# Router products with the weight columns stationary, and rank and total behind the first row tile

## The edit

The router product now takes the 20 weight columns as the stationary operand and moves h through, 512 and 128 tokens at a time, for each k tile as it becomes ready. The result has the 20 logits on the partitions; VectorE copies it to SBUF, and five transposes turn it back. The job "rank" comes directly behind the first row tile and "total" behind that, with the other four row tiles after them; "rank" is written as five products instead of fifteen. "first" waits for the copy of the last row tile.

```diff
--- before.py
+++ after.py
@@ -157,7 +157,8 @@
         out += [Job("out", d + a, [u[a]]) for a in range(2)]
     parts["out"] = out
     before = len(units)
-    parts["sort"] = [Job("rows", i) for i in range(TILES)] + [Job(kind, 0) for kind in ("rank", "total", "first")]
+    parts["sort"] = [Job("rows", 0), Job("rank", 0), Job("total", 0)] + [Job("rows", i) for i in range(1, TILES)]
+    parts["sort"].append(Job("first", 0))
     moe = []
 
     def expert(kind, e):
@@ -406,6 +407,7 @@
         nsq = view(scr, 0, 2, T)
         rs = view(scr, 1280, T)
         xn = view(scr, 1920, 2, T)
+        logits = view(scr, 3200, T)
         lbraw = view(scr, 0, DEPTH, 2 * BW)
         mraw = view(scr, 4096, 2 * LEVELS, HD)
 
@@ -520,6 +522,8 @@
         att_o_full = counted("att_o_full", NAT)
         att_o_out = counted("att_o_out", NAT)
         m_ready = counted("m_ready", KT)
+        logits_full = counted("logits_full", 1)
+        logits_out = counted("logits_out", 1)
         router_full = counted("router_full", 1)
         r_in = counted("r_in", 2)
         r_exp = counted("r_exp", 2)
@@ -794,15 +798,18 @@
                         mm = pe.transpose(dst[:, k * P:(k + 1) * P], h[:, k, j.arg * P:(j.arg + 1) * P], c("ident"))
                 elif j.kind == "rank":
                     pe.wait_ge(group_ready.sem, group_ready.at(l, 1))
-                    for i in range(TILES):
-                        for i2 in range(i + 1):
-                            before = c("tail", 2, P)[:, 1, :] if i2 == i else c("ones")
-                            mm = pe.matmul(dst[:, i * GROUPS:(i + 1) * GROUPS], before, rt[:, 2, i2, :], start=(i2 == 0),
-                                           stop=(i2 == i))
+                    pe.matmul(dst[:, 0:TILES * GROUPS], c("tail", 2, P)[:, 1, :],
+                              rt[:, 2, :, :].rearrange("p i g -> p (i g)"), start=True, stop=False)
+                    for i2 in range(TILES - 1):
+                        after = TILES - 1 - i2
+                        mm = pe.matmul(dst[:, (i2 + 1) * GROUPS:TILES * GROUPS].rearrange("p (i g) -> p i g", g=GROUPS),
+                                       c("ones"), rt[:, 2, i2, :].unsqueeze(1).to_broadcast([P, after, GROUPS]),
+                                       start=False, stop=(after == 1))
                 elif j.kind == "total":
                     for i in range(TILES):
                         mm = pe.matmul(dst[:, 0:GROUPS], c("ones"), rt[:, 2, i, :], start=(i == 0), stop=(i == TILES - 1))
                 elif j.kind == "first":
+                    pe.wait_ge(*out_of(l, n - 1))
                     pe.wait_ge(sel_ready.sem, sel_ready.at(l, 1))
                     for k in range(KT):
                         for i in range(TILES):
@@ -1052,12 +1059,18 @@
                         pv(step)
 
             def router(l):
+                w = pb("wr", KT, 20)
+                for k in range(KT):
+                    pe.wait_ge(h_ready.sem, h_ready.at(l, KT + k + 1))
+                    for b, lo, hi_ in ((4, 0, LAT), (5, LAT, T)):
+                        mm = pe.matmul(ps[0:20, b, 0:hi_ - lo], w[:, k, :], h[:, k, lo:hi_], start=(k == 0),
+                                       stop=(k == KT - 1))
+                mm.then_inc(logits_full.sem, 1)
+                pe.wait_ge(logits_out.sem, logits_out.at(l, 1))
+                alone(pe)
                 for i in range(TILES):
-                    for k in range(KT):
-                        if i == 0:
-                            pe.wait_ge(h_ready.sem, h_ready.at(l, KT + k + 1))
-                        mm = pe.matmul(ps[:, 6, i * 20:(i + 1) * 20], h[:, k, i * P:(i + 1) * P],
-                                       pb("wr", KT, 20)[:, k, :], start=(k == 0), stop=(k == KT - 1))
+                    mm = pe.transpose(ps[:, 4, i * 20:(i + 1) * 20], logits[0:20, i * P:(i + 1) * P],
+                                      c("ident")[0:20, 0:20])
                 mm.then_inc(router_full.sem, 1)
 
             pe.wait_ge(cond_ready, 1)
@@ -1444,10 +1457,11 @@
 
                 og = rt[:, 2, :, :]
                 four = [P, TILES, 4]
-                dve.wait_ge(*full(l, START["sort"] + TILES))
-                dve.tensor_copy(rank[:, :, :], slot(START["sort"] + TILES)[:, 0:TILES * GROUPS].rearrange(
-                    "p (i g) -> p i g", g=GROUPS)).then_inc(*own.tell(*out_at(l, START["sort"] + TILES)))
-                n = START["sort"] + TILES + 1
+                n = job_at("sort", "rank", 0)
+                dve.wait_ge(*full(l, n))
+                dve.tensor_copy(rank[:, :, :], slot(n)[:, 0:TILES * GROUPS].rearrange(
+                    "p (i g) -> p i g", g=GROUPS)).then_inc(*own.tell(*out_at(l, n)))
+                n = job_at("sort", "total", 0)
                 total = slot(n)[:, 0:GROUPS]
                 dve.wait_ge(*full(l, n))
                 dve.tensor_scalar(n_blocks[:, :], total, float(P), 1.0, ALU.is_gt, ALU.add).then_inc(*own.step())
@@ -1777,8 +1791,10 @@
                 gm, gs, m1, m2 = (col(k) for k in range(4))
                 gex, dlt = rt[:, 12, :, :], rt[:, 13, :, 0:1]
                 w1, w2 = rt[:, 10, :, 0:1], rt[:, 10, :, 1:2]
+                dve.wait_ge(logits_full.sem, logits_full.at(l, 1))
+                dve.tensor_copy(logits[0:20, :], banks(4, 2)[0:20, 0:T]).then_inc(*own.tell(logits_out, logits_out.at(l, 1)))
                 dve.wait_ge(router_full.sem, router_full.at(l, 1))
-                dve.tensor_tensor(lt[:, :, :], ps[:, 6, 0:100].rearrange("p (i e) -> p i e", e=20), pb("rb").unsqueeze(1).to_broadcast([P, TILES, 20]), ALU.add).then_inc(*own.step())
+                dve.tensor_tensor(lt[:, :, :], ps[:, 4, 0:100].rearrange("p (i e) -> p i e", e=20), pb("rb").unsqueeze(1).to_broadcast([P, TILES, 20]), ALU.add).then_inc(*own.step())
                 dve.wait_ge(*own.last)
 
                 g4 = lt[:, :, 0:4]
@@ -1929,7 +1945,7 @@
                 pool.wait_ge(cleared, 16 * (NBLK + 1))
                 pool.wait_ge(place_ready.sem, place_ready.at(l, 1))
                 for i in range(TILES):
-                    pool.wait_ge(*out_of(l, START["sort"] + i))
+                    pool.wait_ge(*out_of(l, job_at("sort", "rows", i)))
                     alone(pool)
                     pool.indirect_dma_start(out=all_rows, out_offset=at_place(i), in_=h_rows[:, i, :], in_offset=None)\
                         .then_inc(rows_out.sem, 16)
```

## What the kernel has to compute

```python
def hier_moe(h, w_rg, b_rg, w_re, b_re, w_gate, w_up, w_down):
    g_logits = (h @ w_rg + b_rg).astype(jnp.float32)          # 4 groups
    g_prob = jax.nn.softmax(g_logits, axis=-1)
    g_top_p, g_idx = lax.top_k(g_prob, 1)
    e_logits = (h @ w_re + b_re).astype(jnp.float32).reshape(*h.shape[:-1], N_GROUPS, EXPERTS_PER_GROUP)
    e_sel = jnp.sum(jax.nn.one_hot(g_idx[..., 0], N_GROUPS, dtype=jnp.float32)[..., None] * e_logits, axis=-2)
    e_top, e_idx = lax.top_k(e_sel, TOP_K_INNER)
    w = jax.nn.softmax(e_top, axis=-1) * g_top_p
    ...
    a = jax.nn.silu(jnp.einsum('...d,edf->...ef', h, w_gate)) * jnp.einsum('...d,edf->...ef', h, w_up)
    return jnp.einsum('...ef,efd->...d', a * combine[..., None], w_down)
```

## Baseline

| | before |
|---|---|
| time, median of 3 runs | 2601.32 us (2600.71 to 2601.56) |
| profiled execution, its time | 2601.23 us |
| profiled execution, its span | 2599.6 us |
| PE busy | 2449.6 us (94%) |
| DVE busy | 1078.5 us (41%) |
| ACT busy | 408.0 us (16%) |
| mean granted TensorE clock | 0.967 of full speed |
| router products, L1059, both layers | 160 matmul instructions, 381 ns median |

### One profiled run, no edit

The page is one execution under the profiler, slowest core; times in us unless marked ns, Lnnn a source line. Parts: engine busy times, 40 slices in busy tenths (PEclk is TensorE's granted clock), DMA queues, the critical chain, the costliest instruction groups (busy, mean ns, idle before and its releaser), DMA issues.

```text
span 2599.6 us, 36028 instructions
## 1 busy us (share of the span) xinstructions
PE 2449.6 (94%) x14028; PEld 1737.6 (67%) x14028; DVE 1078.5 (41%) x2233; ACT 408.0 (16%) x700; POOL 265.5 (10%) x415
## 2 busy tenths in 40 slices
PE   6999998999999889999789999899999998999994
PEld 5857775555555678888676666655555557888883
DVE  5657544655553121111165765545655512111112
ACT  2232242000000210000023223300000012000002
POOL 0045231000000010000002532200000001000000
PEclk8999998999999899999999999999999997999997
DMA  7310100333323058888721010023333312888882
GB/s 317 114 33 34 60 23 25 123 144 116 127 106 114 33 200 316 308 312 309 276 107 49 34 43 24 33 97 122 122 114 140 111 65 80 306 310 310 309 308 106
DMA packets 59174, 382.26 MB, mean 147 GB/s; under 512 B 7152, under 2 KB 9632, under 8 KB 18336
## 3 DMA queue, kind: packets, MB, share of 16 engines
q1 hardware_dynamic: 47376, 338.19, 37.1%
q0 software_dynamic: 7872, 30.48, 3.3%
q10 hardware_dynamic: 3792, 11.78, 1.2%
HBM read 363.10 MB, written 21.53 MB: 148 GB/s over the span
## 4 chain that ended last, share of the span: by engine, by line
PE 92%; DVE 3%; issue 2%; ACT 2%; DMA 1%; POOL 0%; DVEq 0%; ACTq 0%; POOLq 0%
PE ps L667 35%; PE ps L821 18%; PE ps L828 9%; PE ps L685 4%; PE ps L713 3%; PE ps L773 3%; PE ps L942 3%; PE ps L659 2%; PE ps L1013 2%; PE ps L856 1%; PE ps L766 1%; PE ps L690 1%; PE ps L1059 1%; PE ps L1027 1%; PE ps L879 1%
## 5 line engine op out<-in xcount | busy, mean ns | idle before, releaser
L667 PE MATMUL ps<-h_sb,ring_sb 128*128 128x512 f32 (+1 forms) x2304 | 639.6, 436 | 0.0
L667 PEld LDWEIGHTS ps<-h_sb,ring_sb 128*128 128x128 f32 x2304 | 354.3, 192 | 276.4 <-issue 276.3
L821 PEld LDWEIGHTS ps<-scr_sb,ring_sb 128*128 128x128 f32 x4096 | 467.3, 192 | 33.4 <-issue 33.4
L821 PE MATMUL ps<-scr_sb,ring_sb 128*128 128x128 f32 x4096 | 467.9, 275 | 3.4 <-ACT scr_sb L1166 3.4
L1507 DVE SCALAR_TENSOR_TENSOR o_sb<-ring_sb,cond_sb,o_sb 128x256 f32<-128x256 f32 x672 | 296.0, 482 | 11.9
L828 PE MATMUL ps<-ring_sb,scr_sb 128*128 128x512 f32 x512 | 231.9, 596 | 1.2 <-DVE scr_sb L1421 1.2
L1433 DVE SCALAR_TENSOR_TENSOR fm_sb<-ps,cs_sb,fm_sb 128x1024 f32 (+1 forms) x48 | 61.6, 1284 | 288.5 <-PE ps L828 288.5
L828 PEld LDWEIGHTS ps<-ring_sb,scr_sb 128*128 128x128 f32 x512 | 92.4, 190 | 95.5 <-issue 93.9
L1160 ACT ACTIVATE scr_sb<-ps 128x640 f32<-128x640 f32 x64 | 45.0, 703 | 684.3 <-PE ps L667 684.3
L667 PE MATMUL ps<-tmr_sb,ring_sb 128*128 128x512 f32 (+1 forms) x512 | 139.5, 435 | 2.2 <-DVE tmr_sb L1412 2.2
L1410 DVE TENSOR_TENSOR scr_sb<-ps,scr_sb 128x640 f32<-128x640 f32 x48 | 39.6, 825 | 225.3 <-PE ps L667 225.3
(11 more groups left out here) (260 smaller groups left out, 2635.4 us busy)
## 6 DMA issues: line engine op xcount, KB each, us to landing
ring_sb<-ws SPq DMA_DIRECT2D x312, 1024.0 KB, 4.9
slot_y<-fm_sb POOLq DMA_DIRECT2D x16, 512.0 KB, 5.8
tmr_sb<-slot_rows POOLq DMA_DIRECT2D x14, 512.0 KB, 4.5
lpa_sb<-lpa ACTq DMA_DIRECT2D x2, 2562.0 KB, 9.1
slot_rows<-zeros POOLq DMA_DIRECT2D x8, 512.0 KB, 8.5
tmr_sb<-wb SPq DMA_DIRECT2D x8, 512.0 KB, 5.7
scr_sb<-wb SPq DMA_DIRECT2D x8, 512.0 KB, 5.9
x_sb<-xT ACTq DMA_DIRECT2D x1, 2560.0 KB, 19.6
```

The source lines that it names most:

```text
L667: mm = pe.matmul(dst[:, lo:hi_], w(k), src(k, lo, hi_), start=(k == 0), stop=(k == n_k - 1))
L821: mm = pe.matmul(dst[:, ft * P:(ft + 1) * P], w[:, k, :], hb[:, k, :], start=(k == 0), stop=(k == KT - 1))
```

## Expected

TensorE was taken to set the end between the last normalised tile and the experts. Saving 15.6 us plus 1.7 us or somewhat more a layer, about 34 us over two layers, gave 2568 us, range 2561 to 2577.

## On the chip

The kernel now needs 1.2% less time.

| | before | after |
|---|---|---|
| time, median | 2601.44 us (2600.71 to 2602.78, 4 runs) | 2569.14 us (2568.61 to 2570.25, 4 runs) |
| ratio to before | 1 | 0.9877, 95% interval 0.9861 to 0.9892 |
| span of the profiled execution | 2599.6 us | 2567.0 us |
| mean granted TensorE clock | 0.967 | 0.977 |
| PE busy | 2449.6 us | 2426.9 us (95%) |

What follows compares the result with a forecast made beforehand.

Steps and rivals of the forecast that it cites:

- The router product nearly keeps pace with h: Router product: at full clock 1.08 us for each k as h arrives, plus 1.7 us allowed for the clock's return.
- Copy and transposes cost 1.65 us: Behind the router product: VectorE copy 0.95 us with hand-overs, five transposes 0.7 us; logits at 897.4 instead of 907.2 us.
- Rank (each token's place in its group) and total (the groups' sizes) in 2.3 to 4.3 us: Ahead of four row tiles: 20 instructions instead of 40, at 0.114 to 0.216 us each, 2.3 to 4.3 us.
- Four row tiles end level with the sorting: Beside 4.5 us of sorting, four row tiles end about level; first block's product starts at 908.5 instead of 924.09 us.
- The block's product at full clock: First block's product behind the row tiles: 80 instructions take 9.2 instead of 10.94 us, 1.7 us a layer or somewhat more.
- The expert loop keeps its length: Expert loop after the stage: it is TensorE's and its length stays unchanged.
- The strongest way to slower: Many waits keep TensorE at 1.2 GHz throughout; router product 17.3 us, some 12 us a layer more, 2625 us; slower 0.01.
- Two layers, about 34 us: Whole kernel: 15.6 us a layer from the earlier start and 1.7 us or somewhat more from the block's product, two layers.
- many waits: Cause given in the slower case for TensorE staying at 1.2 GHz throughout, some 12 us a layer.

## Looking back

### Why the prediction was right in the sum, and where a term of it was off

The prediction said 2568 us; 2569.14 us was measured, against 2601.44 us before. The main cause is the router product (h times the router's 20 weight columns, now with the weights stationary): with it alone in its new form the kernel took 2577.17 us, 24.9 us less than the kernel before, of the 32.3 us that the whole change saved. The other part of the change, rank and total moved ahead of four row tiles, saved 11.3 us when it was made alone. Two things stand behind the router's gain. The product now uses each tile of h as it arrives, and it runs at 2.4 GHz but for some 3 us near its start, where the old one ran at 1.2 GHz from its third tile of h to its end.

How the two share it was measured on kernels that keep h stationary and have the new job order. With the old loops, one token tile after the other, 2590.81 us; with the loops exchanged, so that each tile of h is used as it arrives, 2581.88 us, at a granted clock of 0.50 from less than 2 us after its start to its end; with 120 instead of 20 columns moved by the same 80 instructions, 2566.67 us, the clock back at 1.00 some 5 us after the first product. So the loop order was worth 8.9 us there and the width, by way of the clock, 15.2 us (in the router product itself 6 us a layer, the rest in the jobs that follow at the higher clock). For the changed kernel, whose product moves 512 and 128 columns in 32 instructions, that this split holds too is argued and not measured. In the changed kernel the copy and the five transposes cost 1.45 us a layer of this.

Point by point:

- *The router product nearly keeps pace with h, with 1.7 us lost to the clock.* It did: the product took 10.49 us instead of the 8.69 us of the sum of squares that has the same shape, 1.8 us more, and ended 2.9 us after the last tile of h had come. The pace at full clock, 1.08 us for each tile, was read from the sum of squares, and the return of the clock within 4 us from another stage that multiplies h as it comes after the same pause (0.50, then 0.72, then 1.00). Both carried over.
- *Copy and transposes cost 1.65 us, the logits come 9.8 us sooner.* 0.82 us for the copy and 0.47 us for the transposes, 1.45 us with the hand-overs; the logits came 10.0 us sooner in either layer, counted from the end of the sum of squares.
- *Rank (each token's place in its group) and total (the groups' sizes) in 2.3 to 4.3 us.* 4.2 us, at a granted clock of 0.52: the upper end, since the clock fell again while they ran.
- *Four row tiles end level with the sorting, so that the block's product starts 15.6 us sooner.* This step was mis-sized. The sorting was done at 906.7 us, but the row tiles, begun at 902.3 us at 1.2 GHz, had their last copy at 908.8 us, 6.5 us for the four. Even at full clock they would not have been level with the 4.4 us of the sorting: four times the 1.09 us of eight transposes and a last copy of 1.03 us make 5.4 us, an estimate from the lines of the same trace. Between the logits and the block's product 3.9 us were saved in the first layer and 4.0 in the second, where the prediction had 5.8. The timeline of the changed kernel (start us, us, what, idle before and its releaser) shows the last step of the sorting (L1503), the last copy of a row tile (L1176) and the block's product (L816), which starts behind the copy:

```profile
905.86 0.82 DVE L1503 TENSOR_TENSOR scr_sb<-place_sb,cst_sb 128x640 f32<-128x640 f32 x1
...
907.79 1.02 ACT L1176 ACTIVATE tmr_sb<-ps 128x1024 f32<-128x1024 f32 x1 [0.26 <-PE ps L798]
...
908.87 9.20 PE L816 MATMUL ps<-scr_sb,tmr_sb 128*128 128x128 f32 x80 [1.11 <-ACT tmr_sb L1176]
```

- *The block's product at full clock: 1.7 us a layer or somewhat more.* 1.7 us in the first layer (10.94 to 9.21 us) and 2.9 us in the second (12.10 to 9.21 us). The second layer's size had been read only as "somewhat more"; its 1.2 us go against the 3.7 us that the row tiles cost in both layers.
- *The expert loop keeps its length.* It did, within 1 us: from the start of the experts to the end of the next layer's second sum of squares it was 1205.3 us before and 1206.1 us after.
- *The strongest way to slower, TensorE at 1.2 GHz throughout,* did not come about, but was present in part: rank, total and the first of the row tiles behind them ran largely at 1.2 GHz. In the kernel with the exchanged loops and 120 columns, where rank and total started at full clock, the block's product began 11.4 and 12.5 us after the logits instead of 13.0 us in either layer, so by this comparison the lower clock cost 1.6 and 0.4 us. The price given to that way, 12 us a layer and 2625 us, does not come out of the prediction's own rates. With the router's 17.3 us from 885.3 us on, 0.216 us for each instruction of the later products and transposes, and copies and group choice as it had them, the block's product would end at about 936 us instead of 935.0 us, an estimate, since the kernel before already ran much of the stage at 1.2 GHz; that is about 1 us a layer more.
- *Two layers, about 34 us.* Its terms, 15.6 and 1.7 us a layer, add up to 34.6 us; the 2568 us that it named takes off 33.3 us. The stage gave 32.4 us: the logits came 20 us sooner in the two layers, the way from there to the block's product was 7.9 us shorter, and that product 4.6 us.

What the prediction did not know is why the clock was down in the old router product. It took it as read, and the one cause that it named for a low clock, many waits, does not hold for the long stretch behind them: with each product of the old kernel widened from 20 to 120 columns, in the same loops and behind the same waits, the last 66 instructions took 9.20 instead of 14.27 us, and the kernel 2590.19 us. The runs with 20 and 120 columns show that it was the narrow products. That the new product would get its clock back was carried over from a stage with wide products, without a look at the width; that it came true was luck to that extent. The Trainium skill, in "TensorE: Matmul & The Clock Gate", section "Part 1: The HAM clock gate (the "warmup" mystery)", says that "the default state is throttled, and activity releases the throttle". The traces agree with that for the product that moves 120 columns (0.50 from 887 to 890 us, 1.00 from 891 us on). That being busy by the profile is not enough is what the 20-column product in the same loops shows, busy for 16.8 us on end at a granted clock of 0.50.

### What to carry to other kernels

Read the granted clock of a stretch before you size it: here a product that moved 20 columns stayed at 1.2 GHz for 16.8 us although the profile showed TensorE fully busy, and the jobs behind it began at that clock. Making the wide operand the moving one (24.9 us saved here, the new loop order included), or merely moving more columns than are needed (11.9 us with the old loops, 15.2 us with the exchanged ones), can be faster than the smaller product. All of it was measured in float32 on one core. Where an operand arrives in pieces, loop over the pieces on the outside (8.9 us), and put small products that start a long chain on another engine ahead of bulk work that nobody waits for yet (11.3 us alone); then check which of the two ends last.

### What the runs showed of the hardware

A product that did six times the columns took less time, in two kernels: 66 instructions on the chain took 14.27 us with 20 columns and 9.20 us with 120, and 80 instructions took 16.82 us and 10.84 us. From start to start, one instruction took about 0.21 us at 1.2 GHz with 20 columns, the same as with the 128 columns of the row transposes there (16 in 3.50 us, 0.22 us each), and about 0.14 us with 120 columns, the stretch before the clock's return included. At 2.4 GHz throughout, the 80 instructions of the first block's product, which move 128 columns, took 9.21 us, 0.115 us each. All of these have a stationary operand of 128 columns to load; that the load sets this pace fits the figures, but was not tested by itself. In the changed kernel a load of 20 stationary columns lasted 0.10 us in the profile, against 0.19 us for one of 128 columns in the sum of squares and in the block's product, where such loads overlap, one every 0.115 us.
